# Expert weights of a mixture of experts in transfers of 4 MB (gate, up) and 2 x 2 MB (down), through five slots of 32 KB

## The chip, the cores and the metric

The kernel runs on one core of one Trainium2 chip. The metric is device time in microseconds, the median of several executions; lower is better. Profiles are of one execution each.

## The reference

A hybrid decoder block for 256 tokens of width 1024, with 16 learned tokens put in front, all in float32. Its first half is a mixer: one input projection feeds Mamba-2 heads and gated linear attention heads, and both go into one output projection. Its second half, which the change is about, is a mixture of experts: each token picks 4 of 32 experts, and an expert e computes

```
hgu = xb @ w_gate_up[e] + b_gate_up[e]        # 1024 x 2048
gate, up = split(hgu);  gate = min(gate, 7);  up = clip(up, -7, 7)
y = ((up + 1) * gate * sigmoid(1.702 * gate)) @ w_down[e] + b_down[e]   # 1024 x 1024
```

The four results of a token are summed with softmax weights, the residual is added, and a last RMS normalisation gives the output. The weights of an expert are 8 MiB (gate and up) and 4 MiB (down), so all experts have 384 MiB.

## The kernel before

The program is written out by hand, engine by engine, with semaphores between them. The mixer takes the first 260 us. Its weights pass through four ring tiles of 16 KB per partition: 11 panels of the input projection (rows of 2 KB in DRAM) and 4 parts of the output projection. `MIX_FILLS` counts these 15 loads.

The mixture of experts visits all 32 experts in order; each has 64 slots for tokens. For one expert, TensorE (PE) gathers the chosen tokens by a product with a selection matrix (`gather`, line 952; for the first expert `gather_rows`, line 943, in fp32), multiplies them with gate and up (`gate_up`, line 969), and, after clamping and sigmoid on DVE and ACT and two transposes (line 1037), with down (line 1047). The contribution of the expert before is added by `combine` (line 961) between the second and the third pair of k steps. fp32 matmuls show as two records each: the 32 matmuls of gate and up are 64 records of line 969, and the 16 of down are 32 of line 1047.

Weights come in chunks of 2 MiB, `CHUNKS = 6` per expert: four of 256 rows of gate and up (two k steps each) and two of 512 rows of down. Each chunk is one transfer, issued by SP (line 508 or 563), and lies in one of `NSLOT = 10` slots of 16 KB per partition: four in `early` (free once the mixer's buffers there are), four in the ring of the mixer, two in `last_slots`. A partition holds neighbouring rows: rows 2p and 2p + 1 of a gate-up chunk, 4p to 4p + 3 of a down chunk. So that products match, `feature_rows` picks every second feature of a token for one k step.

Each slot has a semaphore `landed`, which counts 16 per transfer; PE waits for it before it uses the chunk (`chunk_ready`). PE gives a slot back by `used` (chunks 0, 1, 2 and 4), `gu_t` (chunk 3, the end of gate and up) or `yd_t` (chunk 5, the end of down). SP waits for these in order, and refills the slot with the chunk ten places on (`next_fill`, `chunk_used`). The first ten transfers (`first_fill`) are issued while the mixer ends, each when its buffer is free. SP's one queue takes all of them in order.

The lines that matter are these:

```
gate_up_chunk(chunk(1), 1)          # waits for chunk 1, then 2 k steps
combine()
gate_up_chunk(chunk(2), 2)
w = chunk(3)...                     # waits for chunk 3
...
for i in range(4, 6):
    w = chunk(i)...                 # waits for chunk 4, then for chunk 5
```

Of the kernel before, what the change touches and what calls it, by code (L numbers as in the profile page):

```python
# [33 lines left out]
P = 128  # L34
D = 1024
KC = D // P
# [18 lines left out]
NE = 32  # L55
# [54 lines left out]
def hybrid_moe_kernel(nc, x, meta, mix_w, w_in, conv_w, conv_b, dt_bias, a_log, d_skip, ssd_w, w_up,  # L110
                      b_decay, gla_w, w_out, ffn_w, w_router, b_router, w_gu, b_gu, w_dn, b_dn, fin_w, out):
    with ExitStack() as ctx:
# [168 lines left out]
        filled = [sem(f"filled{i}") for i in range(MRING)]  # L281
        landed = [sem(f"landed{i}") for i in range(NSLOT)]
        used = sem("used")
        consts = sem("consts")
        before_g = sem("before_g")
        v_link = sem("v_link")
# [146 lines left out]
        def conv_chunk(n):  # L433

            return n - B_C + 8 if n < XS else n - XS

        slots = ([early[:, i, :] for i in range(4)] + [ring[:, (MIX_FILLS + i) % MRING, :] for i in range(MRING)]
                 + [last_slots[:, i, :] for i in range(2)])

        def chunk_source(e, i):  # L440

            if i < 4:
                return w_gu[0, bass.ds(e, 1), i * 256:(i + 1) * 256, :].rearrange("o (p k) n -> p (o k n)", p=P)
            return w_dn[0, bass.ds(e, 1), (i - 4) * 512:(i - 3) * 512, :].rearrange("o (p k) n -> p (o k n)", p=P)

        def in_first_sweep(c):

            return c % NSLOT, c // NSLOT + 1

        def first_sweep_fills(slot):  # L450

            return len([c for c in range(CHUNKS * NE) if c % NSLOT == slot])

        def key_tiles(j):

# [23 lines left out]
        def _(sp):  # L479
# [23 lines left out]
                    sp.dma_start(par_rows[r:r + n, :], src).then_inc(par_in, 16)  # L503
                    r += n

            def first_fill(c):

                sp.dma_start(slots[c], chunk_source(c // CHUNKS, c % CHUNKS)).then_inc(landed[c], 16)

            for f in range(MIX_FILLS):  # L510
                if f == 1:
                    small_loads()
                if f == NP + 1:

                    sp.wait_ge(kx_t, NCH - 1)
                    sp.dma_start(x_rows, x[0].rearrange("(t p) n -> p t n", p=P)).then_inc(x_again, 16)
                if f == NP + 2:
                    first_fill(0)
                    sp.wait_ge(o_t, 8)
                    sp.dma_start(ffnw, ffn_w.broadcast_to([P, D])).then_inc(ffnw_in, 16)  # L520
                    first_fill(1)
                    sp.wait_ge(msq_t, 1)
                    first_fill(2)
                if f >= MRING:
                    sp.wait_ge(pj_full, full(FIRST + 4 * (f - MRING + 1) - 1))
                if f < NP:
                    c = PANELS[f]
                    sp.dma_start(ring[:, f % MRING, :].rearrange("p (k n) -> p k n", k=KC),
                                 w_in[0, :, c:c + 512].rearrange("(k p) n -> p k n", p=P)).then_inc(filled[f % MRING], 16)
                else:  # L530
                    r = (f - NP) * 512
                    sp.dma_start(ring[:, f % MRING, :].rearrange("p (k n) -> p k n", k=4),
                                 w_out[0, r:r + 512, :].rearrange("(k p) n -> p k n", p=P)).then_inc(filled[f % MRING], 16)

            sp.wait_ge(z_v, 16)
# [12 lines left out]
            first_fill(8)  # L548
            first_fill(9)

            def chunk_used(e, i):

                if i in (3, 5):
                    sp.wait_ge((gu_t, yd_t)[i // 5], e + 1)
                else:
                    sp.wait_ge(used, e * 4 + (min(i, 3) + 1))
# [8 lines left out]
            with sp.Fori(0, TURNS) as r:  # L565
                for q in range(CHUNKS * TURN):
                    next_fill(r, q)
            for q in range(CHUNKS * NE - NSLOT - CHUNKS * TURN * TURNS):
                next_fill(TURNS, q)

            def sweep(p):
                with sp.Fori(0, NE) as e:
                    sp.wait_ge(done_t, p)
                    for i in range(CHUNKS):
                        chunk_used(e + (p * NE - 1), i)
                        sp.dma_start(slots[i], chunk_source(e, i)).then_inc(landed[i], 16)

            more_sweeps(sp, most_chosen(sp), sweep)
            for t in range(2):
# [70 lines left out]
        def _(pe):  # L650
# [315 lines left out]
            def gate_up(k, w, up):  # L966

                for half in range(2):
                    last = mm(bk[up][half * SLOTS:(half + 1) * SLOTS, :], xg[:, k, :],  # L969
                              w[:, k % 2, up * D + half * 512:up * D + (half + 1) * 512],  # L970
                              start=False, stop=(k == KC - 1), skip_group_check=True)
                return last

# [15 lines left out]
            def chunk_ready(r, j, i):  # L989

                slot, fill = in_first_sweep(CHUNKS * j + i)
                pe.wait_ge(landed[slot], r * (16 * CHUNKS * TURN // NSLOT) + 16 * fill)
                return slots[slot]

            def chunk_again(p, e, i):

                pe.wait_ge(landed[i], e * 16 + (p * NE * 16 + 16 * (first_sweep_fills(i) - NE + 1)))
                return slots[i]

            def gate_up_chunk(chunk, i):  # L1000

                w = chunk.rearrange("p (k n) -> p k n", k=2)
                for k in (2 * i, 2 * i + 1):
                    for up in range(2):
                        last = gate_up(k, w, up)
                last.then_inc(used, 1)

            def one_expert(e, p, chunk, final):

                pe.wait_ge(xg_rest, e + (p * NE + 1))  # L1010
                gate_up_chunk(chunk(1), 1)
                pe.wait_ge(ys_a, e + (p * (NE + 1) + 1))
                combine()
                gate_up_chunk(chunk(2), 2)
                w = chunk(3).rearrange("p (k n) -> p k n", k=2)
                for k in (6, 7):
                    last = gate_up(k, w, 0)
                last.then_inc(gate_t, 1)
# [19 lines left out]
                    last.then_inc(at_t, 1)  # L1038
                pe.wait_ge(gt_a, e + (p * NE + 1))
                down_bias()  # L1040
                for i in range(4, 6):
                    w = chunk(i).rearrange("p (k n) -> p k n", k=4)
                    for j in range(4):
                        if i == 4 and j % 2 == 0:
                            pe.wait_ge(at_v, e * 2 + (p * NE * 2 + j // 2 + 1))
                        for half in range(2):
                            last = mm(bk[2][half * SLOTS:(half + 1) * SLOTS, :], actT[:, j, i - 4, :],  # L1047
                                      w[:, j, half * 512:(half + 1) * 512],
                                      start=False, stop=(i == 5 and j == 3), skip_group_check=True)
                    last.then_inc(used if i == 4 else yd_t, 1)  # L1050
                if not final:
                    pe.wait_ge(esel_v, e + (p * NE + 2))
                    gate_up_bias()
                    pe.wait_ge(xg_a, e + (p * NE + 2))
                    gate_up_chunk(chunk(CHUNKS), 0)

            def first_experts(p, chunk):

                pe.wait_ge(late_in, 4 * 16)
                pe.wait_ge(esel_v, p * NE + 1)  # L1060
                gate_up_bias()
                if isinstance(p, int):
                    first_gather = gather_rows
                    pe.wait_ge(pick_rows_v, 1)
                else:
                    first_gather = gather
                    pe.wait_ge(pick_v, p * NE)
# [4 lines left out]
                gate_up_chunk(chunk, 0)  # L1072
                first_gather(range(4, KC)).then_inc(gath_t, 1)

            def last_sum(p):
# [3 lines left out]

            def again(p, e):  # L1080

                return lambda i: chunk_again(p, e + i // CHUNKS, i % CHUNKS)

            first_experts(0, chunk_ready(0, 0, 0))
            with pe.Fori(0, TURNS) as r:
# [821 lines left out]
```

## Time and profile before

| | us |
|---|---|
| median of 3 executions (lowest to highest) | 1196.18 (1195.45 to 1197.65) |
| the profiled execution | 1196.52 |
| its span, first to last instruction | 1194.6 |
| matmul (PE) busy | 1136.4 |
| weight loads (PEld) busy | 538.5 |
| DVE, ACT, POOL busy | 357.0, 232.6, 101.2 |
| mean granted TensorE clock | 0.996 of full speed |

PE counts as busy while matmuls run; a weight load can run beside a matmul. The page cuts the span into 40 slices of 29.9 us and gives busy tenths for each engine and for the 16 DMA engines, and the rate in GB/s. Other views used are the chain of waits that ended last, the list of groups of instructions, the timeline of one engine, and the DMA issues with the time from issue to landing.

### The profile page before, as it was taken

To read this page: it belongs to the slowest core of one execution; us is meant where nothing else is said; L and a number is where in the kernel's file an instruction comes from. 1 tells how busy PE (TensorE), PEld (TensorE's weight loads), DVE (VectorE), ACT (ScalarE), POOL (GpSimd) and SP (SyncE) were. 2 spreads that over 40 slices of the span, in tenths; PEclk is the share of its full clock that TensorE was granted. 3 is DMA by queue.
4 is the path that set the end of the run, shared out by engine and by line. 5 is a ranking of instruction groups with operands and counts; after the bars stand their busy time and mean duration, and the time that the engine had idled before them with its cause. 6 is when DMAs were issued, how large, how long until landed. Compare 5 with 4: busy or idle time off the path is not lost.

```text
span 1194.6 us, 17804 instructions
## 1 busy us (share of the span) xinstructions
PE 1136.4 (95%) x7226; PEld 538.5 (45%) x7226; DVE 357.0 (30%) x852; ACT 232.6 (19%) x476; POOL 101.2 (8%) x102
## 2 busy tenths in 40 slices
PE   7889989999999999999999999999999999999996
PEld 6789868884333333333333333333333333333332
DVE  6987785764111111111111221111111111111112
ACT  5665445553000000000000000000000000000002
POOL 3323222660000000000000000000000000000000
PEclk9999999999999999999999999999999999999999
DMA  9334426868999999999999999999999999999995
GB/s 317 114 108 142 142 107 278 312 226 334 421 428 427 427 428 429 430 427 428 428 430 429 430 427 428 428 428 430 427 428 428 430 429 428 428 428 429 428 428 225
DMA packets 46186, 439.65 MB, mean 368 GB/s; under 512 B 7035, under 2 KB 7109, under 8 KB 21574
## 3 DMA queue, kind: packets, MB, share of 16 engines
q1 hardware_dynamic: 45844, 438.22, 88.2%
q0 software_dynamic: 304, 0.92, 0.2%
q8 instruction: 26, 0.43, 0.1%
q14 instruction: 10, 0.08, 0.0%
q10 hardware_dynamic: 2, 0.00, 0.0%
HBM read 438.08 MB, written 1.05 MB: 368 GB/s over the span
## 4 chain that ended last, share of the span: by engine, by line
PE 65%; DMA 18%; DVE 9%; ACT 4%; issue 3%; POOL 0%; SPq 0%; DVEq 0%; ACTq 0%; POOLq 0%
PE bank L969 24%; PE bank L1047 16%; DMA ring<-in_w_gate_up_dram 7%; DMA early<-in_w_gate_up_dram 7%; DMA last_slots<-in_w_gate_up_dram 4%; PE bank L683 4%; PE bank L961 4%; PE bank L685 3%; PE bank L684 3%; PE bank L985 2%; PE bank L978 2%; DVE u_tmp L1803 2%; PE bank L1037 2%; PE bank L952 2%; ACT u_tmp L1310 1%
## 5 line engine op out<-in xcount | busy, mean ns | idle before, releaser
L1803 DVE TENSOR_SCALAR u_tmp<-bank 128x512 f32<-128x512 f32 x32 | 22.1, 692 | 657.1 <-PE bank L969 657.1
L969 PE MATMUL bank<-early,reg_s 128*64 128x512 f32 x832 | 186.0, 596 | 4.4 <-DMA early<-in_w_gate_up_dram 3.8
L969 PE MATMUL bank<-ring,reg_s 128*64 128x512 f32 x800 | 179.0, 597 | 3.8 <-DMA ring<-in_w_gate_up_dram 3.8
L1108 ACT ACTIVATE reg_s<-bank 128x128 f32<-128x128 f32 (+8 forms) x144 | 57.3, 421 | 352.4 <-PE bank L1047 245.9
L1310 ACT ACTIVATE u_tmp<-u_tmp 128x512 f32<-128x512 f32 x32 | 20.2, 630 | 497.8 <-DVE u_tmp L1803 497.8
L969 PEld LDWEIGHTS bank<-early,reg_s 128*64 128x64 f32 x832 | 57.2, 137 | 129.2 <-issue 117.4
L683 PE MATMUL bank<-uh,wh 128*128 128x272 f32 (+1 forms) x352 | 105.2, 299 | 9.0 <-DVE wl L1436 9.0
L969 PEld LDWEIGHTS bank<-ring,reg_s 128*64 128x64 f32 x800 | 55.4, 137 | 125.0 <-issue 117.5
L685 PE MATMUL bank<-uh,wl 128*128 128x272 f32 (+1 forms) x352 | 101.2, 288 | 0.0
L684 PE MATMUL bank<-ul,wh 128*128 128x272 f32 (+1 forms) x352 | 101.0, 287 | 0.0
L969 PE MATMUL bank<-last_slots,reg_s 128*64 128x512 f32 x416 | 93.0, 596 | 2.1 <-DMA last_slots<-in_w_gate_up_dram 2.1
L620 POOL TENSOR_TENSOR wl<-ring,wh 128x512 fp32r<-128x512 f32 x60 | 81.2, 1354 | 148.8 <-ACT wh L1108 148.6
L1047 PE MATMUL bank<-ring,reg_s 128*64 128x512 f32 x416 | 92.1, 596 | 0.0
L1047 PE MATMUL bank<-early,reg_s 128*64 128x512 f32 x416 | 92.1, 596 | 0.0
L1108 ACT ACTIVATE wh<-ring 128x512 fp32r<-128x512 f32 x120 | 69.8, 622 | 16.5 <-PE bank L685 16.5
L683 PEld LDWEIGHTS bank<-uh,wh 128*128 128x128 f32 x352 | 67.5, 192 | 11.1 <-DVE reg_c L1465 7.3
L684 PEld LDWEIGHTS bank<-ul,wh 128*128 128x128 f32 x352 | 67.2, 191 | 0.0
L685 PEld LDWEIGHTS bank<-uh,wl 128*128 128x128 f32 x352 | 67.1, 191 | 0.0
L1436 DVE TENSOR_TENSOR wl<-ring,wh 128x512 fp32r<-128x512 f32 x60 | 57.8, 963 | 31.0 <-ACT wh L1108 30.7
L961 PE MATMUL bank<-reg_s 64*128 64x512 f32 x264 | 65.6, 616 | 0.7 <-ACT reg_s L1108 0.7
L969 PEld LDWEIGHTS bank<-last_slots,reg_s 128*64 128x64 f32 x416 | 28.8, 137 | 65.1 <-issue 60.7
L1047 PEld LDWEIGHTS bank<-early,reg_s 128*64 128x64 f32 x416 | 28.7, 137 | 62.5 <-issue 62.2
(282 smaller groups left out, 1215.8 us busy)
## 6 DMA issues: line engine op xcount, KB each, us to landing
early<-in_w_gate_up_dram SPq DMA_DIRECT2D x52, 2048.0 KB, 30.3
ring<-in_w_gate_up_dram SPq DMA_DIRECT2D x50, 2048.0 KB, 31.9
ring<-in_w_down_dram SPq DMA_DIRECT2D x26, 2048.0 KB, 31.5
last_slots<-in_w_gate_up_dram SPq DMA_DIRECT2D x26, 2048.0 KB, 31.3
early<-in_w_down_dram SPq DMA_DIRECT2D x26, 2048.0 KB, 33.1
last_slots<-in_w_down_dram SPq DMA_DIRECT2D x12, 2048.0 KB, 33.8
ring<-in_w_in_dram SPq DMA_DIRECT2D x11, 2048.0 KB, 8.0
ring<-in_w_out_dram SPq DMA_DIRECT2D x4, 2048.0 KB, 8.1
```

What stands on the lines that cost most here:

```text
L620: g.tensor_tensor(halves(wl, b)[1], panel_halves(n)[1], halves(wh, b)[1].bitcast(F32), ALU.subtract).then_inc(wl_g, 1)
L683: mm(o, w0, u0, start=first, stop=False, skip_group_check=unchecked)
L684: mm(o, w0, u1, start=False, stop=False, skip_group_check=unchecked)
L685: return mm(o, w1, u0, start=False, stop=final, skip_group_check=unchecked)
L952: last = mm(bk[bank][:, k * SLOTS:(k + 1) * SLOTS], feature_rows(parts[i][:, t, :], k), pick[:, t, :], start=(t == 0 and i == 0), stop=(t ...
L961: last = mm(bk[4 + 2 * t + half][:, :], gT[r:r + SLOTS, t * P:(t + 1) * P], yS[r:r + SLOTS, :], start=False, stop=False, skip_group_check= ...
L969: last = mm(bk[up][half * SLOTS:(half + 1) * SLOTS, :], xg[:, k, :], w[:, k % 2, up * D + half * 512:up * D + (half + 1) * 512], start=Fal ...
L1047: last = mm(bk[2][half * SLOTS:(half + 1) * SLOTS, :], actT[:, j, i - 4, :], w[:, j, half * 512:(half + 1) * 512], start=False, stop=(i == ...
L1108: return a.activation(out, in_, ACT.Copy)
L1310: a.activation(sigS, gateS, ACT.Sigmoid, scale=ALPHA).then_inc(sig_a, 1)
L1436: v.tensor_tensor(halves(wl, b)[0], panel_halves(n)[0], halves(wh, b)[0].bitcast(F32), ALU.subtract).then_inc(wl_v, 1)
L1803: v.tensor_scalar(by_hidden_tile(gateS), hidden_rows(bk[0][:, :]), LIMIT, None, ALU.min).then_inc(clip_v, 1)
```

## The change

`CHUNKS` becomes 3: gate and up are two chunks of 512 rows (four k steps, 4 MiB), down is one chunk of two halves (2 MiB each). `NSLOT` becomes 5, each slot of 32 KB per partition made from two neighbouring old ones. A partition of a gate-up chunk holds rows 4p to 4p + 3, and `feature_rows` picks every fourth feature. The first ten transfers are still of 2 MiB, two per slot, at the same places in SP's order. After that a gate-up chunk is one transfer; it waits for `gu_t` or `yd_t`. A down chunk is two transfers, and each half waits for `used`, which PE now raises after the first and second pair of k steps and after the third. PE waits for a whole chunk before it uses any of it: both halves of down count on one `landed`. Only the last expert's second gate-up chunk is issued in halves, with a semaphore `last_in` for the second. The mixer's panels and the slots in its ring both move on by one tile.

```diff
-CHUNKS = 6
-NSLOT = 10
+CHUNKS = 3
+NSLOT = 5
+FIRST_FILLS = 10
...
-            slot = ring[:, (m // 4) % MRING, :]
+            slot = ring[:, (m // 4 + 1) % MRING, :]
...
-            return tokens.rearrange("p (c q k) -> p c k q", c=KC // 2, k=2)[:, k // 2, k % 2, :]
+            return tokens.rearrange("p (c q k) -> p c k q", c=2, k=4)[:, k // 4, k % 4, :]
...
+        slots = ([early[:, 2 * i:2 * i + 2, :].rearrange("p a n -> p (a n)") for i in range(2)]
+                 + [ring[:, 2 * i:2 * i + 2, :].rearrange("p a n -> p (a n)") for i in range(2)]
+                 + [last_slots[:, :, :].rearrange("p a n -> p (a n)")])
+
+        def gate_up_rows(e, g):
+
+            return w_gu[0, bass.ds(e, 1), g * 512:(g + 1) * 512, :].rearrange("o (p k) n -> p (o k) n", p=P)
+
+        def down_rows(e, half):
+
+            return w_dn[0, bass.ds(e, 1), half * 512:(half + 1) * 512, :].rearrange("o (p k) n -> p (o k) n", p=P)
...
+        def landed_by(c):
+
+            fills = range(c % NSLOT, c + 1, NSLOT)
+            return sum(32 if f < NSLOT or f % CHUNKS == 2 else 16 for f in fills)
...
-            def next_fill(r, q):
-
-                e, i = (NSLOT + q) // CHUNKS, (NSLOT + q) % CHUNKS
-                chunk_used(r * TURN + q // CHUNKS, q % CHUNKS)
-                slot = q % NSLOT
-                sp.dma_start(slots[slot], chunk_source(r * TURN + e, i)).then_inc(landed[slot], 16)
...
+            def next_fill(r, c):
+
+                slot, e, g = c % NSLOT, r * TURN + c // CHUNKS, c % CHUNKS
+                before_e, before_g = r * TURN + (c - NSLOT) // CHUNKS, (c - NSLOT) % CHUNKS
+                if g == 2:
+
+                    for half in range(2):
+                        sp.wait_ge(used, before_e * 2 + (half + 1))
+                        sp.dma_start(down_slot(slot, half), down_rows(e, half)).then_inc(landed[slot], 16)
+                    return
+                sp.wait_ge((gu_t, yd_t)[before_g - 1], before_e + 1)
+                if isinstance(r, int) and r * TURN * CHUNKS + c == CHUNKS * NE - 2:
+
+                    sp.dma_start(gate_up_slot(slot)[:, 0:2, :], gate_up_rows(e, g)[:, 0:2, :]).then_inc(landed[slot], 16)
+                    sp.dma_start(gate_up_slot(slot)[:, 2:4, :], gate_up_rows(e, g)[:, 2:4, :]).then_inc(last_in, 16)
+                    return
+                sp.dma_start(gate_up_slot(slot), gate_up_rows(e, g)).then_inc(landed[slot], 16)
...
             def one_expert(e, p, chunk, final):
 
                 pe.wait_ge(xg_rest, e + (p * NE + 1))
-                gate_up_chunk(chunk(1), 1)
+                gate_up_pair(gate_up_slot(chunk(0)), 1)
                 pe.wait_ge(ys_a, e + (p * (NE + 1) + 1))
                 combine()
-                gate_up_chunk(chunk(2), 2)
-                w = chunk(3).rearrange("p (k n) -> p k n", k=2)
+                w = gate_up_slot(chunk(1))
+                gate_up_pair(w, 2)
+                if final and isinstance(p, int):
+                    pe.wait_ge(last_in, 16)
...
-                for i in range(4, 6):
-                    w = chunk(i).rearrange("p (k n) -> p k n", k=4)
+                slot = chunk(2)
+                for h in range(2):
+                    w = down_slot(slot, h)
...
-                    last.then_inc(used if i == 4 else yd_t, 1)
+                last.then_inc(yd_t, 1)
```

## Rows read from the trace of the kernel before

**Rows 1.** The page: span, DMA in 40 slices, packets.
```profile
span 1194.6 us, 17804 instructions
...
DMA  9334426868999999999999999999999999999995
GB/s 317 114 108 142 142 107 278 312 226 334 421 428 427 427 428 429 430 427 428 428 430 429 430 427 428 428 428 430 427 428 428 430 429 428 428 428 429 428 428 225
DMA packets 46186, 439.65 MB, mean 368 GB/s; under 512 B 7035, under 2 KB 7109, under 8 KB 21574
```

**Rows 2.** Stretches: PE, PEld, DVE, ACT, POOL busy, clock, DMA share, GB/s.
```profile
22.00:26.00 4.00, 4.00 (x34) 4.00 (x33) 2.96 (x10) 2.87 (x5) 1.17 (x1) 1.00 1.06 389
1100.00:1150.00 50.00, 47.06 (x300) 17.15 (x298) 9.04 (x24) 3.94 (x9) 0.00 (x0) 1.00 1.01 428
```

**Rows 3.** The chain of waits in order of time: start, us, engine and line.
```profile
300.50 7.02 PE bank L1047 x32
...
308.54 7.02 PE bank L969 x32
315.55 1.92 PE bank L961 x8
...
328.35 7.02 PE bank L1047 x32
...
892.45 42.69 DMA early<-in_w_gate_up_dram
...
1060.14 7.04 PE bank L1047 x32
...
1118.88 7.04 PE bank L1047 x32
```

**Rows 4.** Timeline of SP: issue of the first, second, fourth, sixth and last refill.
```profile
281.56 0.35 SPq L563 DMA_DIRECT2D early<-in_w_down_dram  x1
...
287.89 0.34 SPq L563 DMA_DIRECT2D early<-in_w_down_dram  x1
...
296.83 0.33 SPq L563 DMA_DIRECT2D early<-in_w_gate_up_dram  x1
...
307.69 0.33 SPq L563 DMA_DIRECT2D ring<-in_w_gate_up_dram  x1
...
1134.72 0.47 SPq L563 DMA_DIRECT2D early<-in_w_down_dram  x1
```

**Rows 5.** The same five transfers: size, us from issue to landing.
```profile
early<-in_w_down_dram SPq DMA_DIRECT2D x1, 2048.0 KB, 7.6
...
early<-in_w_down_dram SPq DMA_DIRECT2D x1, 2048.0 KB, 8.2
...
early<-in_w_gate_up_dram SPq DMA_DIRECT2D x1, 2048.0 KB, 10.9
...
ring<-in_w_gate_up_dram SPq DMA_DIRECT2D x1, 2048.0 KB, 10.8
...
early<-in_w_down_dram SPq DMA_DIRECT2D x1, 2048.0 KB, 45.1
```

**Rows 6.** Timeline of PE at the end: last expert's transposes, down product.
```profile
1173.65 0.44 PE L1025 MATMUL bank<-ident,reg_s 128*128 128x128 f32 x2
...
1176.90 7.09 PE L1047 MATMUL bank<-early,reg_s 128*64 128x512 f32 x32
```

**Rows 7.** Groups by shape: count, busy us, mean ns, idle us before.
```profile
L952 PEld LDWEIGHTS bank<-reg_s,tables 128*128 128x128 bf16 x496 | 44.7, 98 | 0.0
...
L807 PEld LDWEIGHTS bank<-reg_s,reg_r 128*128 128x128 f32 x48 | 7.2, 190 | 1.4 <-issue 1.0
...
L943 PEld LDWEIGHTS bank<-reg_s,reg_m 128*128 128x128 f32 x32 | 3.9, 196 | 1.6 <-DVE reg_s L1773 0.8 <-issue 0.8
...
L1751 DVE TENSOR_REDUCE sq<-reg_m 128x64 bf16<-128x256 f32 x1 | 0.6, 592 | 0.0
...
L1749 DVE TENSOR_TENSOR reg_m<-expert_no,sq 128x256 f32<-128x256 f32 x1 | 0.4, 426 | 0.0
```

More of the change, by code:

```diff
@@ L435, in conv_chunk, with gate_up_slot, down_slot @@
             return n - B_C + 8 if n < XS else n - XS
[L437 to L452, printed above, removed]
+        slots = ([early[:, 2 * i:2 * i + 2, :].rearrange("p a n -> p (a n)") for i in range(2)]
[5 more added lines that the diff above has]
+            return w_dn[0, bass.ds(e, 1), half * 512:(half + 1) * 512, :].rearrange("o (p k) n -> p (o k) n", p=P)
+        def gate_up_slot(slot):
+            return slots[slot].rearrange("p (k n) -> p k n", k=4)
+        def down_slot(slot, half):
+            return slots[slot][:, half * SLOT:(half + 1) * SLOT].rearrange("p (k n) -> p k n", k=4)
+        def landed_by(c):
+            fills = range(c % NSLOT, c + 1, NSLOT)
+            return sum(32 if f < NSLOT or f % CHUNKS == 2 else 16 for f in fills)
         def key_tiles(j):
@@ L504, in small_loads, with first_fill @@
                     r += n
-            def first_fill(c):
-                sp.dma_start(slots[c], chunk_source(c // CHUNKS, c % CHUNKS)).then_inc(landed[c], 16)
+            def first_fill(q):
+                c, half = q // 2, q % 2
+                e, g = c // CHUNKS, c % CHUNKS
+                if g < 2:
+                    sp.dma_start(gate_up_slot(c)[:, 2 * half:2 * half + 2, :],
+                                 gate_up_rows(e, g)[:, 2 * half:2 * half + 2, :]).then_inc(landed[c], 16)
+                else:
+                    sp.dma_start(down_slot(c, half), down_rows(e, half)).then_inc(landed[c], 16)
             for f in range(MIX_FILLS):
@@ L527, in _ @@
                     c = PANELS[f]
-                    sp.dma_start(ring[:, f % MRING, :].rearrange("p (k n) -> p k n", k=KC),
+                    sp.dma_start(ring[:, (f + 1) % MRING, :].rearrange("p (k n) -> p k n", k=KC),
                                  w_in[0, :, c:c + 512].rearrange("(k p) n -> p k n", p=P)).then_inc(filled[f % MRING], 16)
@@ L531, in _ @@
                     r = (f - NP) * 512
[L532 removed]
+                    sp.dma_start(ring[:, (f + 1) % MRING, :].rearrange("p (k n) -> p k n", k=4),
                                  w_out[0, r:r + 512, :].rearrange("(k p) n -> p k n", p=P)).then_inc(filled[f % MRING], 16)
@@ L549, in _ @@
             first_fill(9)
[L551 to L556, printed above, removed]
-            def next_fill(r, q):
-                e, i = (NSLOT + q) // CHUNKS, (NSLOT + q) % CHUNKS
-                chunk_used(r * TURN + q // CHUNKS, q % CHUNKS)
-                slot = q % NSLOT
-                sp.dma_start(slots[slot], chunk_source(r * TURN + e, i)).then_inc(landed[slot], 16)
[L565 to L569, printed above, removed]
+            def next_fill(r, c):
[12 more added lines that the diff above has]
+                sp.dma_start(gate_up_slot(slot), gate_up_rows(e, g)).then_inc(landed[slot], 16)
+            with sp.Fori(0, TURNS - 1) as r:
+                for c in range(NSLOT, NSLOT + CHUNKS * TURN):
+                    next_fill(r, c)
+            for c in range(NSLOT, CHUNKS * (NE - TURN * (TURNS - 1))):
+                next_fill(TURNS - 1, c)
             def sweep(p):
@@ L573, in sweep @@
                     sp.wait_ge(done_t, p)
-                    for i in range(CHUNKS):
-                        chunk_used(e + (p * NE - 1), i)
-                        sp.dma_start(slots[i], chunk_source(e, i)).then_inc(landed[i], 16)
+                    sp.wait_ge(used, e * 2 + p * NE * 2)
+                    sp.dma_start(gate_up_slot(0), gate_up_rows(e, 0)).then_inc(landed[0], 16)
+                    sp.wait_ge(gu_t, e + p * NE)
+                    sp.dma_start(gate_up_slot(1), gate_up_rows(e, 1)).then_inc(landed[1], 16)
+                    sp.wait_ge(yd_t, e + p * NE)
+                    for half in range(2):
+                        sp.dma_start(down_slot(2, half), down_rows(e, half)).then_inc(landed[2], 16)
             more_sweeps(sp, most_chosen(sp), sweep)
@@ L987, in down_bias, with chunk_ready, chunk_again, gate_up_pair @@
                 last.then_inc(db_t, 1)
[L989 to L1003, printed above, removed]
+            def chunk_ready(r, j, g):
+                c = CHUNKS * j + g
+                slot = c % NSLOT
+                pe.wait_ge(landed[slot], r * 64 + landed_by(c))
+                return slot
+            def chunk_again(p, e, g):
+                per, total = (16, 16, 32)[g], landed_by(max(c for c in range(CHUNKS * NE) if c % NSLOT == g))
+                pe.wait_ge(landed[g], e * per + (p * NE * per + (total - NE * per + per)))
+                return g
+            def gate_up_pair(w, pair):
+                for k in (2 * pair, 2 * pair + 1):
                     for up in range(2):
                         last = gate_up(k, w, up)
-                last.then_inc(used, 1)
+                if pair < 2:
+                    last.then_inc(used, 1)
             def one_expert(e, p, chunk, final):
                 pe.wait_ge(xg_rest, e + (p * NE + 1))
-                gate_up_chunk(chunk(1), 1)
+                gate_up_pair(gate_up_slot(chunk(0)), 1)
                 pe.wait_ge(ys_a, e + (p * (NE + 1) + 1))
                 combine()
-                gate_up_chunk(chunk(2), 2)
-                w = chunk(3).rearrange("p (k n) -> p k n", k=2)
+                w = gate_up_slot(chunk(1))
+                gate_up_pair(w, 2)
+                if final and isinstance(p, int):
+                    pe.wait_ge(last_in, 16)
                 for k in (6, 7):
@@ L1054, in one_expert @@
                     pe.wait_ge(xg_a, e + (p * NE + 2))
-                    gate_up_chunk(chunk(CHUNKS), 0)
+                    gate_up_pair(gate_up_slot(chunk(CHUNKS)), 0)
             def first_experts(p, chunk):
@@ L1071, in first_experts @@
                 pe.wait_ge(xg_a, p * NE + 1)
-                gate_up_chunk(chunk, 0)
+                gate_up_pair(gate_up_slot(chunk), 0)
                 first_gather(range(4, KC)).then_inc(gath_t, 1)
```

11 lines of the change are left out of this document (6 added, 5 removed).

## The prediction

> **What bounds the kernel now.** First the page: matmul is busy for 95% of 1194.6 us, but the DMA line stands at 9 (at 421 to 430 GB/s) from the twelfth slice to the last but one [rows 1]. Two resources look full, so the share does not tell which one sets the end. The chain of waits does [rows 3]. Early in the mixture of experts it runs through PE alone: one expert's down product starts at 300.50 and the next at 328.35, a pace of 27.85 us. From 892.45 on it steps through DMA, and down products two experts apart start at 1060.14 and 1118.88, so 29.37 us per expert. That is the time of 12 MiB at 428 GB/s, the rate of the stretch 1100 to 1150 [rows 2]. So PE lives off a stock at first, has used it up after some twenty experts, and from then on the weight stream sets the end. At PE's pace alone the last down product would start at 300.50 + 31 x 27.85 = 1163.9, not at 1176.9 [rows 3, 6]: PE becomes the bound only if the stream got 13 us faster.
>
> The end is therefore three things: when the stream first runs without gaps, what a unit of 2 MiB takes in it, and what PE still does after the last landing. The transfers' rows give all three. Landing is issue plus the listed time [rows 4, 5]: 289.2, 296.1, 307.7, 318.5 for the first, second, fourth and sixth refill, and 1134.72 + 45.1 = 1179.8 for the last (the 182nd). From the sixth to the last there are 176 units, (1179.8 - 318.5)/176 = 4.894 us each, without a gap. A transfer that finds an idle queue lands after 7.6 us, so 2.7 us more than its data.
>
> **The change, part by part.** Loads before 281 us, the order in which slots are given back, bias and activation work keep their number and times; the two ring shifts (+1 panel, +1 slot) cancel. That part costs nothing.
>
> *Start of the stream.* The first two refills are still two halves (issued 281.56 and 287.89). Then the change lets go: where one 2 MiB refill left ahead of 296.83 and one at it, there is now one of 4 MiB at 296.83, after the whole second chunk is consumed, and the next of 4 MiB at 307.69, after the down product [rows 4]. A 4 MiB unit of data takes 2 x 4.894 - 0.07 = 9.72 us (below). First: 296.83 + 2.7 + 9.72 = 309.3. Its data end near 307.9 and the next transfer needs part of its 2.7 us to begin (about half, an estimate), so the queue runs dry once more and the second lands at 307.69 + 2.7 + 9.72 = 320.1. That is again six units, against 318.5 before: +1.6 us. From there issues keep ahead: the next expert's first chunk gives back its halves at 308.54 + 3.5 = 312 and 315.6, its second at 315.6 + 1.92 + 7.02 = 324.5 [rows 3], and the data queued by then last until 328. Bounds: +0.5 if the second follows without a gap, +2.2 if other traffic falls on them.
>
> *A unit in the full stream.* The packet count [rows 1] fits one packet per partition row: 46186 less 21574 under 8 KB leaves 24612, and 192 weight transfers x 128 partitions are 24576. So a unit is 8 packets of 16 KB on each of 16 DMA engines. The input projection's panels have rows of 2 KB, 64 packets per engine, and go at 389 GB/s [rows 2], 5.39 us per 2 MiB. 56 packets more cost 0.50 us: 8.9 ns each. A gate or up transfer of 4 MiB with 32 KB per partition has 8 packets in place of 16 and saves 8 x 8.9 ns = 71 ns. Of 60 gate-up refills two are in the term above and the very last is still issued as two halves: 57 x 71 ns = -4.0 us. No row shows a packet of 32 KB; bounds 0 (if large packets already hide their overhead) and -8 (if a packet of 16 KB costs twice what the slope from 2 KB gives). I take the slope, the only row that varies the packet.
>
> *The wait before the last down product.* Before, the first down half could start while the second was landing: PE starts at 1176.90, 2.9 us ahead of the last landing at 1179.8 [rows 4 to 6]. Now both halves count on one semaphore, which PE waits for before any of the 32 matmuls. Nothing is queued beside them; combine, normalisation and store all stand behind. Is PE there by then? Chunk one of the last expert lands four units (19.58 us) before the end; from it 7.02 (four k) + 1.92 (combine) + 7.02 + 3.25 (from 1173.65 to 1176.90) = 19.21 us [rows 3, 6], so the landing is last: +2.9 us, at most +3.5 if PE trails. In earlier experts the same wait costs nothing: from the landing of the second chunk an expert takes 27.85 - 7.02 - 1.92 = 18.9 us of PE and the next first chunk lands 19.5 us later.
>
> *The gather's reads.* A slot now holds four neighbouring rows per partition, so TensorE's stationary operand for the gather is read at a step of four elements in place of two. From the second expert on it is bf16 (98 ns a load, [rows 7]), 8 bytes apart; L943 reads at 8 bytes already, in fp32, at 196 ns against 190 for a contiguous L807. So I put bf16 at 0; PE has 29.37 - 27.85 = 1.5 us per expert to spare against the stream, 32 ns for each of the 48 loads. The first expert's gather (L943, 32 loads) is fp32 and goes to a step of 16 bytes. By the nearest row (8 bytes) that costs 0. But the reduction L1751, which reads each element 128 bytes from the last, takes 592 ns for 256 elements where L1749 takes 426 with near ones: 0.65 ns more per element. 128 elements x 0.65 = 83 ns, x 32 loads = 2.7 us, all of it ahead of the second refill's release, with the stream idle, so it shifts the whole stream. Bounds 0 and 32 x 196 ns = 6.3. I take 2.7, because at 16 bytes as at 128 no two reads fall close together.
>
> The Trainium skill (SBUF — State Buffer, section SBUF: two separate sides, with its note on cachelines under Door 1) says that SBUF lines hold 16 bytes, that two hits per line are needed for the full rate, and that each step to a new line is paid for. By it 8 bytes are free, as L943's row agrees, and 16 bytes are not; By the rule the 2.7 stays in the sum; by L943's row alone it would go.
>
> *Waits, issues.* Fewer of both on SP (0.33 us an issue, hidden behind a queue tens of us deep): 0.
>
> **Sum**, on the profiled execution (span 1194.6, 1196.5 in all, 0.3 above the median of 1196.18): +1.6 - 4.0 + 2.9 + 2.7 = +3.2 us. On the median 1199.4, a slowdown of 0.27%.
>
> **Rivals.** (A) *The 16-byte step is free.* For it: 196 against 190 ns at 8 bytes; against it: L1751. The sum without 2.7 is +0.5, 1196.7: no change that can be measured, which here means within 0.2% (2.4 us). This is the case on the other side. (B) *Large packets save nothing*, because at 16 KB the overhead is already covered. For it: the slope comes from 2 KB rows; against: 56 packets did cost 0.50 us. The 4.0 falls away: 1203.4, or 1200.7 together with A. (C) *Each transfer has a fixed cost of its own in the full queue.* Panel and expert transfers are equal in number per byte, so the rows cannot tell it from the data's own time. It decides from 57 x 98 ns on (then the total falls under -2.4); at 100 ns more per merge the time is 1193.7. Against: evenly spaced landings of 4.894 us leave little that is not data. (D) *The change doesn't make 32 KB packets*: if the transfer's inner run is one row, gate and up go in 8 KB and down in 4 KB packets. 16 packets more per engine for 59 gate-up transfers and 24 more for 62 down halves, at 8.9 ns, are 8.4 + 13.2; with 1.7, 2.9 and 2.7 that is +29, 1225. Both sides are contiguous over four rows, so I think it unlikely.
>
> **Chances.** Forecast (steps paid, packets save) 0.43; A 0.27; B 0.13; C 0.12; D 0.04; 0.01 left over. Of the forecast a quarter may end within 0.2%, of A nearly all. Slower by over 0.2%: 0.33 + 0.12 + 0.04 = 0.49; within: 0.10 + 0.26 + 0.02 = 0.38; faster: 0.13. The range takes in B's 1203.4 and C's 1193.7: 1193.5 to 1203.5. Forecast's own: 1198 to 1201.
>
> **What would show it.** Landings of two 4 MiB transfers near 309 and 320 (plus 3 if the step is paid); 16 KB packets down to about 9000 and as many fewer in all; 29.2 to 29.3 us per expert in the late part; L943's loads near 280 ns; the last down product starting at its transfer's landing, not ahead of it. It is wrong if the late pace stays at 29.37 (B) or falls under 29.1 (C), if L943 stays at 196 (A), if PE is found waiting inside the first twenty experts, or if packets below 16 KB multiply (D).

## The result and the profile after

The changed kernel takes 1206.51 us in the median of four runs (1203.44 to 1207.35), the kernel before 1196.43: a ratio of 1.0075, 95% interval 1.0061 to 1.0089. The forecast was 1199.4 with a range up to 1203.5: slower was right, by how much was not. The profiled execution is the shortest of the four (1203.44 us, span 1201.5, 6.9 more than before). The readings here account for its 6.9 us, not for the 10.1 between the medians.

The page after (span, DMA in 40 slices, packets), beside [rows 1]:

```profile
span 1201.5 us, 17513 instructions
...
GB/s 322 114 100 141 141 106 294 302 232 266 378 429 430 429 430 435 428 435 431 427 434 432 425 434 434 423 434 434 423 435 433 423 435 433 424 434 434 423 428 189
DMA packets 37690, 439.64 MB, mean 366 GB/s; under 512 B 6091, under 2 KB 6165, under 8 KB 20630
...
early<-in_w_gate_up_dram SPq DMA_DIRECT2D x24, 4096.0 KB, 33.0
```

37690 - 20630 = 17060 packets of 8 KB and more, where there were 24612: one 32 KB packet per partition of a 4 MiB transfer. The eleventh slice, where the stream starts, fell from 421 to 378 GB/s.

PE's timeline after (start, us, engine and line), first expert and end; the row at 1115.61 is the second gate-up unit of the third expert from the end:

```profile
274.51 4.00 PE L967 MATMUL bank<-reg_s,reg_m 128*128 128x64 f32 x16
278.44 6.20 PE L993 MATMUL bank<-early,reg_s 128*64 128x512 f32 x16
284.57 3.95 PE L967 MATMUL bank<-reg_s,reg_m 128*128 128x64 f32 x16
289.18 3.65 PE L993 MATMUL bank<-early,reg_s 128*64 128x512 f32 x16 [0.66 <-ACT reg_s L1137]
...
1115.61 7.09 PE L993 MATMUL bank<-ring,reg_s 128*64 128x512 f32 x32 [0.61 <-DMA ring<-in_w_gate_up_dram]
...
1183.96 7.09 PE L1076 MATMUL bank<-early,reg_s 128*64 128x512 f32 x32 [0.20 <-DMA early<-in_w_down_dram]
```

L967 is the fp32 gather, L993 gate and up, L1076 down. Before, the gather's two groups took 2.10 us each and both pairs of gate and up 3.65; the first of each:

```profile
275.69 2.10 PE L943 MATMUL bank<-reg_s,reg_m 128*128 128x64 f32 x16
277.71 3.65 PE L969 MATMUL bank<-early,reg_s 128*64 128x512 f32 x16
```

Weight loads after, by shape (count, busy us, mean ns), beside [rows 7]:

```profile
L976 PEld LDWEIGHTS bank<-reg_s,tables 128*128 128x128 bf16 x496 | 51.0, 116 | 0.0
...
L967 PEld LDWEIGHTS bank<-reg_s,reg_m 128*128 128x128 f32 x32 | 7.6, 328 | 1.6 <-DVE reg_s L1802 0.8 <-issue 0.8
```

Stretches after (busy times, granted clock, DMA share, GB/s), as [rows 2]:

```profile
274.00:278.00 4.00, 4.00 (x23) 3.49 (x16) 1.31 (x8) 1.64 (x3) 0.00 (x0) 0.85 0.98 418
278.00:282.00 4.00, 4.00 (x13) 1.42 (x14) 0.00 (x0) 0.00 (x0) 0.00 (x0) 0.50 0.21 86
282.00:286.00 4.00, 4.00 (x16) 1.96 (x13) 0.00 (x0) 0.00 (x0) 0.00 (x0) 0.80 0.21 41
...
300.00:350.00 50.00, 49.41 (x316) 18.27 (x314) 9.36 (x26) 4.54 (x10) 0.00 (x0) 1.00 0.96 398
```

Behind sixteen loads of some 330 ns the granted clock is 0.50, the lower level (1.2 GHz), from 278 to 282 us, and the first pair's products take 6.20 us for 3.65. Two such stretches before:

```profile
270.00:274.00 4.00, 4.00 (x12) 2.60 (x12) 2.38 (x12) 1.23 (x4) 0.00 (x0) 0.57 0.98 418
...
278.00:282.00 4.00, 4.00 (x22) 1.57 (x18) 0.00 (x0) 0.00 (x0) 0.00 (x0) 1.00 0.20 82
```

So that execution had a drop too (0.57 from 270 to 274 us), but ahead of its gather; from 274 to 298 us its clock was 1.00.

Issues after, and us to landing, as [rows 4, 5]:

```profile
284.85 8.51 SPq L575 DMA_DIRECT2D early<-in_w_down_dram  x2
301.96 0.33 SPq L583 DMA_DIRECT2D early<-in_w_gate_up_dram  x1
312.91 0.33 SPq L583 DMA_DIRECT2D ring<-in_w_gate_up_dram  x1
...
329.92 0.33 SPq L583 DMA_DIRECT2D last_slots<-in_w_gate_up_dram  x1
341.24 0.34 SPq L583 DMA_DIRECT2D early<-in_w_gate_up_dram  x1
```
```profile
early<-in_w_gate_up_dram SPq DMA_DIRECT2D x1, 4096.0 KB, 13.3
ring<-in_w_gate_up_dram SPq DMA_DIRECT2D x1, 4096.0 KB, 12.3
...
last_slots<-in_w_gate_up_dram SPq DMA_DIRECT2D x1, 4096.0 KB, 15.9
early<-in_w_gate_up_dram SPq DMA_DIRECT2D x1, 4096.0 KB, 14.8
early<-in_w_down_dram SPq DMA_DIRECT2D x1, 2048.0 KB, 41.7
```

The chain of waits late in the stream, as [rows 3]; the last row is the wait for the transfer behind the last down product:

```profile
922.16 7.04 PE bank L1076 x32
...
1039.00 7.04 PE bank L1076 x32
...
1142.24 41.67 DMA early<-in_w_down_dram
```

**Where the 6.9 us came from.** From the gather's start to the first 4 MiB issue it is 301.96 - 274.51 = 27.45 us, before 296.83 - 275.69 = 21.14: +6.3, of which 3.75 are the two gather groups and 2.55 the slower first pair. This gather starts 1.2 earlier, so the issue moves by 5.1. (Over all traces of this case the start lies between 274.1 and 276.6 us, and no run tests why.) The sixth unit lands at 312.91 + 12.3 = 325.2 for 318.5: +6.7, so the coarser release adds 1.6. From there to the last landing (1183.9) are 858.7 us for 861.3: -2.6. The pace is (1039.00 - 922.16)/4 = 29.21 us per expert for 29.37. But the six units from 325.2 to 356.0 (341.24 + 14.8) take 30.8 us, 1.6 more than at that pace. From the last landing to the end it is 17.6 us for 14.8: +2.8. Sum: 6.7 - 2.6 + 2.8 = 6.9.

### The profile page after: what moved, and what is told of

The parts are those of the page before. It is cut to its first block, busy times and chain, and to the rows that moved or that the text cites. A ratio compares the mean times of both kernels' runs of the same rounds, so it can differ in the third digit from the quotient of the medians.

```text
span 1201.5 us, 17513 instructions
## 1 busy us (share of the span) xinstructions
PE 1145.0 (95%) x7226; PEld 551.9 (46%) x7226; DVE 356.9 (30%) x852; ACT 232.7 (19%) x476; POOL 101.0 (8%) x102
## 2 busy tenths in 40 slices
DMA packets 37690, 439.64 MB, mean 366 GB/s; under 512 B 6091, under 2 KB 6165, under 8 KB 20630
## 4 chain that ended last, share of the span: by engine, by line
PE 64%; DMA 20%; DVE 8%; ACT 4%; issue 2%; POOL 0%; DVEq 0%; ACTq 0%; SPq 0%; POOLq 0%
PE bank L993 24%; PE bank L1076 15%; DMA early<-in_w_gate_up_dram 7%; DMA ring<-in_w_gate_up_dram 7%; PE bank L707 4%; PE bank L709 3%; PE bank L708 3%; DMA early<-in_w_down_dram 3%; PE bank L985 3%; DMA last_slots<-in_w_gate_up_dram 3%; PE bank L1009 2%; PE bank L1002 2%; PE bank L976 2%; DVE u_tmp L1832 1%; PE bank L1065 1%
## 5 line engine op out<-in xcount | busy, mean ns | idle before, releaser
L993 PE MATMUL bank<-early,reg_s 128*64 128x512 f32 x832 | 187.0, 602 | 5.0 <-DMA early<-in_w_gate_up_dram 4.3
L993 PE MATMUL bank<-ring,reg_s 128*64 128x512 f32 x800 | 177.2, 595 | 4.8 <-DMA ring<-in_w_gate_up_dram 4.8
L993 PEld LDWEIGHTS bank<-early,reg_s 128*64 128x64 f32 x832 | 57.9, 138 | 130.7 <-issue 118.7
L993 PEld LDWEIGHTS bank<-ring,reg_s 128*64 128x64 f32 x800 | 57.0, 137 | 123.2 <-issue 117.3
L993 PE MATMUL bank<-last_slots,reg_s 128*64 128x512 f32 x416 | 92.1, 595 | 2.2 <-DMA last_slots<-in_w_gate_up_dram 2.2
L1076 PE MATMUL bank<-early,reg_s 128*64 128x512 f32 x416 | 92.1, 595 | 0.2 <-DMA early<-in_w_down_dram 0.2
L1076 PE MATMUL bank<-ring,reg_s 128*64 128x512 f32 x416 | 92.1, 595 | 0.0
L1465 DVE TENSOR_TENSOR wl<-ring,wh 128x512 fp32r<-128x512 f32 x60 | 56.8, 946 | 30.9 <-ACT wh L1137 30.8
L993 PEld LDWEIGHTS bank<-last_slots,reg_s 128*64 128x64 f32 x416 | 29.6, 137 | 63.7 <-issue 60.9
L1076 PEld LDWEIGHTS bank<-early,reg_s 128*64 128x64 f32 x416 | 28.7, 137 | 62.8 <-issue 61.7
```

Source lines behind the costliest of these rows:

```text
L1465: v.tensor_tensor(halves(wl, b)[0], panel_halves(n)[0], halves(wh, b)[0].bitcast(F32), ALU.subtract).then_inc(wl_v, 1)
```

## Experiments

Medians, and ratios to the kernel before on the same chip with 95% intervals. The runs were made on several chips, so runs of different chips are compared by their ratios; the ratios are those on record, not quotients of the medians:

| run | median us | ratio |
|---|---|---|
| e1 first rows as before | 1199.62 | 1.0026 (1.0016 to 1.0036) |
| e2 before, 16-byte step alone | 1202.49 | 1.0045 (1.0032 to 1.0058) |
| e4 as e1, two transfers of 16 KB packets | 1202.83 | 1.0054 (1.0041 to 1.0067) |
| e5 as e1, one transfer of 16 KB packets | 1203.86 | 1.0059 (1.0046 to 1.0072) |
| e6 as e1, last expert in halves | 1199.85 | 1.0024 (1.0011 to 1.0037) |
| e7 as e1, first two refills in halves | 1197.72 | 1.0018 (1.0007 to 1.0028) |
| e8 = e6 + e7 | 1196.33 | 1.0003 (0.9994 to 1.0012) |
| e9 before, gather twice | 1211.74 | 1.0123 (1.0107 to 1.0138) |
| e10 as e8, bf16 parts in order | 1196.88 | 1.0006 (0.9994 to 1.0019) |
| e11 changed kernel, bf16 parts in order | 1205.99 | 1.0077 (1.0062 to 1.0092) |
| e12 changed kernel again | 1206.51 | 1.0088 (1.0071 to 1.0104) |
| e13 as e8, last two experts in halves | 1195.74 | 0.9988 (0.9978 to 0.9999) |
| e14 = e13 + parts in order | 1195.71 | 0.9987 (0.9976 to 0.9998) |
| e15 as e13, last four in halves | 1197.52 | 1.0003 (0.9993 to 1.0013) |
| e16 as e13, first six refills in halves | 1194.00 | 0.9978 (0.9969 to 0.9987) |

**The first gather.** Theory: its loads and the clock behind them are what the forecast lacked. Rival: the stream or the tail. e1 keeps the first expert's rows as they were, e2 gives the kernel before the 16-byte step alone (the first expert's features are then mixed up), e12 is the changed kernel, e9 lengthens the gather without a longer step.

```diff
 e1, first_fill:
+                if e == 0 and g < 2:
+                    rows = w_gu[0, 0, (2 * g + half) * 256:(2 * g + half + 1) * 256, :]
+                    sp.dma_start(..., rows.rearrange("(p k) n -> p k n", p=P))...
 e1 and e2, gather_rows (e1: c=4, k=2; e2: c=2, k=4):
-  feature_rows(xw[:, t, :], k)
+  first_feature_rows(xw[:, t, :], k)
 e9, gather_rows:
-                for k in ks:
+                for k in [k for k in ks for _ in range(2)]:
```

> The changed kernel, but the first expert's gate and up chunks keep the old layout (two neighbouring rows per partition), so that its fp32 gather reads at a step of two elements again. Theory (the 16-byte step of 32 weight loads and the clock that falls with it make up most of the loss): loads of that gather back at 196 ns, its two halves at 2.1 us each, second chunk given back near 296.8 us as before, and the time falls by 5 us against the changed kernel's fastest run or more: 1196.4 + 1.5 (later refills) + 2.9 (wait before the last down product) - 2.6 (larger packets) = 1198.2. Rival (the coarser slots cost the time): no more than 2 us better than the changed kernel, 1203 to 1206.

> The kernel before, with one change: the first expert's gather reads the tokens at a step of four elements (its features then don't match the weights, so the first expert's part of the output is not the reference's). Theory: weight loads 196 to 328 ns, each half of the gather 1.9 us longer, granted clock at half in part of it, the refills 5 us later and the end too: 1201.5, up to 1206 where the clock stays low longer. Rival (the step is not what costs): 1196.4.

> The changed kernel itself, for its clock: theory (the granted clock drops because of the long loads of the fp32 gather): in this profile, too, the clock is under 0.8 within 275 to 295 us and one of the first expert's two first groups of gate/up products takes over 5 us instead of 3.65. Rival (the drops fall anywhere by chance): no drop there, both groups at 3.65 us and a span some 2.5 us shorter. Time as before, 1206.5.

> The kernel before with each pair of products of the first expert's gather issued twice (same bank, same result), at its 8-byte step: 32 more loads of some 131 ns, 4.2 us of TensorE time in the same two places as the slow loads, but with twice the products in it. Theory: the granted clock falls because the loads at a 16-byte step leave the array with few columns to multiply; here it stays at 1.00, the products of the first pair take 3.65 us, and the time is 1196.8 + 4.2 = 1201.0 at most. Rival: any lengthening of the gather lowers the clock: the pair takes over 5 us and the time is 1202.5, as with the 16-byte step alone.

PE's timeline of e1, then of e12, then of e9:

```profile
276.09 2.10 PE L975 MATMUL bank<-reg_s,reg_m 128*128 128x64 f32 x16
278.12 3.65 PE L1001 MATMUL bank<-early,reg_s 128*64 128x512 f32 x16
```
```profile
274.07 4.00 PE L967 MATMUL bank<-reg_s,reg_m 128*128 128x64 f32 x16
277.99 5.04 PE L993 MATMUL bank<-early,reg_s 128*64 128x512 f32 x16
282.96 3.95 PE L967 MATMUL bank<-reg_s,reg_m 128*128 128x64 f32 x16
287.57 5.35 PE L993 MATMUL bank<-early,reg_s 128*64 128x512 f32 x16 [0.66 <-ACT reg_s L1137]
```
```profile
276.40 3.98 PE L943 MATMUL bank<-reg_s,reg_m 128*128 128x64 f32 x32
280.31 3.65 PE L969 MATMUL bank<-early,reg_s 128*64 128x512 f32 x16
283.90 3.98 PE L943 MATMUL bank<-reg_s,reg_m 128*128 128x64 f32 x32
288.54 5.35 PE L969 MATMUL bank<-early,reg_s 128*64 128x512 f32 x16 [0.66 <-ACT reg_s L1108]
...
432.73 4.98 PE L969 MATMUL bank<-early,reg_s 128*64 128x512 f32 x16 [3.04 <-issue]
```

With the old rows the groups are back at 2.10 and 3.65 us, and the kernel is some 6.9 us faster (1199.62 for 1206.51; ratio 1.0026 for 1.0075 and, in e12, 1.0088); the step alone costs the kernel before 5.7 (1202.49 for 1196.80 beside it). In all five profiles with a gather of 4 us (after, e2, e9, e11, e12) a pair of the first expert is slow and the clock falls under 0.8 between 275 and 295 us; in none of the twelve with 2.10 us does it fall there (before and e7 have a drop ahead of the gather, from 270 to 274 us, the other ten none from 262 to 294). In e9 the loads have the old step, so the longer step is not needed for the drop: here it comes behind a second gather group of 4 us at the old step. The first pair keeps 3.65 us:

```profile
290.00:294.00 4.00, 4.00 (x16) 1.23 (x14) 4.00 (x4) 2.59 (x3) 0.00 (x0) 0.74 0.16 70
```

The 15 us that e9 loses say nothing on the gather: at five places, one in each five experts, TensorE stands for some 3 us with nothing waited for, as at 432.73, the instruction queue moves 1.16 MB for 0.43, and TensorE never waits for a weight transfer again. Why the added instructions bring that about was not tested.

**Packets or transfers.** Theory: the size of a packet saves time. Rival (C): the number of transfers does.

```diff
 e4, next_fill, as e1 with:
-  sp.dma_start(gate_up_slot(slot), gate_up_rows(e, g))...
+  (two dma_starts, of [:, 0:2, :] and [:, 2:4, :])
 e5, as e1: the longest run of one descriptor set to 16384 bytes
```

> As the run with the first expert's old layout, but each gate-up refill of 4 MiB goes out as two transfers of 2 MiB with 16 KB packets, issued one behind the other at the same point. Theory (a packet of 32 KB or a merged transfer saves some 45 to 71 ns per refill): 2.6 to 4 us slower than with one transfer, 1201 to 1202; down products in the late part 29.37 us apart in place of 29.21. Rival (size doesn't matter in a full queue): the same time as with one transfer, 1198.2.

> As the run with the first expert's old layout: gate-up refills are still one transfer of 4 MiB, but its runs are cut to packets of 16 KB. If the saving is per packet: as slow as the two transfers, 1201 to 1202, packets back near 46000. If it is per transfer: as fast as one transfer of 32 KB packets, 1198.2.

The chain of waits of e1, of e4, then of e5; the two rows of each are four experts apart:

```profile
917.49 7.04 PE bank L1084 x32
...
1034.37 7.04 PE bank L1084 x32
```
```profile
920.94 7.04 PE bank L1088 x32
...
1038.41 7.04 PE bank L1088 x32
```
```profile
921.04 7.04 PE bank L1084 x32
...
1038.51 7.04 PE bank L1084 x32
```

(1038.41 - 920.94)/4 = 29.37 us per expert in e4, the pace of before; e5 has the same, in one transfer. e1 has 29.22. It is 4.2 us faster than e5, from which only the packets differ, and 3.2 faster than e4. So packets of 32 KB save time, and merging transfers of 16 KB packets does not (e5 is no faster than e4).

**Whole units at both ends.** Theory: whole units cost 1.6 us at the start and 2.9 at the end. Rival: what TensorE does ends as late as the stream anyway.

```diff
 e6, last expert (e13: last two, e15: last four): each second half on a semaphore of its own
+  sp.dma_start(<second half>).then_inc(second, 16)
+  pe.wait_ge(second, 16)              # ahead of the second half's products
 e7, refills 6 and 7 (e16: 6, 7, 9, 10, 12, 13):
+  sp.wait_ge((early_a, early_d)[i], before_e + 1)   # first half used
+  sp.dma_start(<first half>)...
+  sp.wait_ge((gu_t, yd_t)[i], before_e + 1)
+  sp.dma_start(<second half>)...
 e10, e11, e14: parts[i] written in the gather's order, so its bf16 loads step by one element
```

> The kernel with the first expert's rows laid out as before (median 1199.62) and beside it the last expert's first gate/up unit and its down rows waited for by halves, as the kernel before does at the end. Theory: the whole units at the end cost the 2.9 us of the prediction, because the last down product starts only when the last of 4 MiB has landed; by halves it has its first half done by then, and what is left is one half, 3.6 us: about 1196.7, with the down product's first half ahead of the last landing. Rival: TensorE's own chain (last gate/up pair, activation, transposes) ends as late as the last landing, so the halves are worth 0.2 to 0.5 us: about 1199.2.

> The kernel with the first expert's rows laid out as before (median 1199.62) and beside it the first two 4 MiB refills issued as halves, each released when TensorE has used that half. Theory: the coarser release at the start of the stream holds 1.5 us: about 1198.1, with the sixth unit landed 1.5 us earlier. Rival: what is queued already keeps the DMA engines fed over the start and the halves bring nothing: 1199.6.

> First expert's rows as before, start and tail both by halves, 4 MiB in one transfer of 32 KB packets everywhere between. Theory (start 1.5, tail 2.9, packets keep their 3.2): about 1195.2, 1.6 us faster than the kernel before. Rival, in which the tail is bound by TensorE's chain: about 1197.8, no faster than before.

> Start and tail by halves (1196.33), and the three bf16 parts of the token rows stored in the order in which the gather reads them, so that its loads step by one element instead of four. Theory: in the kernel with halves TensorE's chain is the last to end (its down product starts at 1176.21 us with no wait for a DMA, and the stream's rate has fallen off by 1175), so the 3 us that larger packets save in the stream are hidden behind it, and the slower loads of the bf16 gather (118 ns for 98) are on the path, not beside it as predicted; with loads at 98 ns or less TensorE gains 0.08 us or more an expert, 2.5 us over 31 experts, and the time is about 1193.5. Rival: the stream still binds, or the strided splitting on VectorE and ScalarE delays the second expert by as much: 1196.3.

> The changed kernel with the bf16 parts in the gather's order and nothing else. Theory: there the stream's last landing releases the last down product (0.20 us of wait, TensorE's chain 0.2 us ahead), so faster bf16 loads are worth 0 in an execution without clock drops on the path, and up to 1.5 us where TensorE's chain is late by one: 1206.5 to 1205. Rival (the bf16 loads are a cost of the change): 2.5 us, 1204.0.

The changed kernel raises `used` behind the first and second pair of k steps alone, so e7 adds a signal behind the third and one behind the first down half. In its trace the sixth unit lands at 307.66 + 9.9 = 317.6 us, in e1's at 308.18 + 12.3 = 320.5; counted from the start of each gather that is 2.5 us earlier, and 0.9 earlier than before, so such a landing is good to about 1 us. The ratio falls from 1.0026 to 1.0018, which the intervals do not separate.

The last expert's halves alone bring nothing clear of the noise (e6 against e1). PE's timeline of e8 shows why; the rows are two of its last waits for a weight transfer, the second the very last, and the last down product:

```profile
1108.81 7.09 PE L1017 MATMUL bank<-ring,reg_s 128*64 128x512 f32 x32 [0.61 <-DMA ring<-in_w_gate_up_dram]
...
1138.02 7.09 PE L1017 MATMUL bank<-early,reg_s 128*64 128x512 f32 x32 [0.70 <-DMA early<-in_w_gate_up_dram]
...
1176.21 7.09 PE L1112 MATMUL bank<-early,reg_s 128*64 128x512 f32 x32
```

For the last 38.2 us before its down product TensorE waits for no transfer: it began the unit of 1138 us when all 4 MiB had landed, and stays behind by what it could have used earlier. My own explanation of that, that the slower bf16 loads are on the path, fell: in e10 and e11 they are 98 ns again and the time is that of e8 and e12 within the intervals; TensorE still waits at each unit's landing. Halves for the last two experts test whether whole units hold it:

> Start and tail by halves (1196.33), and now the units of the last two experts, not of the last alone, waited for by halves. Theory: in the kernel with halves TensorE last waits for a whole 4 MiB unit at 1138.02 us and then works 38.2 us with no wait for a DMA, while the 16 MiB behind that unit take 39 us to land; whole units hold TensorE back by the half unit that it could have used earlier, 3.5 us of products, and that hides what the larger packets save. With the units of expert 30 by halves too, TensorE is 3.5 us further on, the last down product starts near 1172.7, its second half waits for nothing or for the landing near 1175.5, and the time is about 1192.8, 3.6 us faster than the kernel before. Rival: the stream's end already binds and 1 us at most is to be had, 1195.5; or another unit further up holds the chain in the same way, 1196.3.

> The same, and beside it the bf16 parts in the gather's order (loads of 98 ns for 118). Theory: TensorE is then held by landings to within a half unit of the end, so 0.08 us an expert is worth 0.2 us at most over the last two: 1192.6. Rival (TensorE's pace over all experts sets the end): 2.5 us under the kernel with the last two experts in halves.

> As with the last two experts by halves (ratio 0.9988 to the kernel before), now the last four. Theory: whole units hold TensorE back by up to 3.5 us at the last one that it waits for, and over every expert behind it TensorE wins back what its pace is shorter than the stream's, some 29.2 - 27.9 = 1.3 us; two more experts by halves move the last down product forward by another 1.3 to 2.6 us until the stream's own end (about 1175) binds: a ratio of 0.996 to 0.998. Rival (the end of the stream binds already): 0.9988, no change.

PE's timeline of e13, the same two places:

```profile
1110.37 7.09 PE L1015 MATMUL bank<-ring,reg_s 128*64 128x512 f32 x32 [0.61 <-DMA ring<-in_w_gate_up_dram]
...
1176.51 7.09 PE L1110 MATMUL bank<-early,reg_s 128*64 128x512 f32 x32
```

From this unit to the last down product it is 68.35 us in the changed kernel (1183.96 - 1115.61), 67.40 in e8 and 66.14 in e13. So halves are worth 0.95 us for the last expert and 1.3 for the one before, not the 3.5 of the theory: the last wait for a whole unit only moves up, to 1110.37 (a unit that came 1.6 us later in this execution than in e8's). In the medians the step from e8 to e13 is 0.15%, and the intervals overlap; e14 is like e13. e15 did not go on from there. Its last waits are for halves, the last at 1171.62, where the stream binds, and that stream was no faster than the one before. Two things set it apart from e13: its halves are transfers of 16 KB packets again, now for four experts, and TensorE's loop over five experts runs one turn less, with the rest written out. The stretch 300 to 350 of e13, then of e16, shows where e13's stream loses:

```profile
300.00:350.00 50.00, 49.69 (x278) 17.05 (x276) 5.88 (x18) 2.87 (x6) 0.00 (x0) 1.00 0.98 408
```
```profile
300.00:350.00 50.00, 49.70 (x282) 17.20 (x281) 6.22 (x19) 3.53 (x8) 0.00 (x0) 1.00 1.01 424
```

> Tail by halves for the last two experts (ratio 0.9988), and at the start not two but six 4 MiB refills by halves (those of experts 2, 3 and 4). Theory: behind the two first refills the stream runs dry again where whole units wait for TensorE: in that kernel's trace 324 to 342 us move at 339, 415, 448, 393, 328 and 355 GB/s in 3 us steps, 380 on the mean against 431, which is 2.1 us of stream lost; by halves this stretch runs at 425 to 431, the end comes 1 to 2 us earlier and the ratio is 0.997. Rival: the loss is only moved on to the next whole unit, or TensorE's chain from 1110 us on binds: 0.9988 again.

Before, this stretch ran at 424 GB/s; 408 is 50 x 16/424 = 1.9 us of stream. With six refills by halves it is 424 again, the last down product starts at 1174.83, and e16 takes 1194.00 us, 2.6 less than the kernel before beside it (1196.56), with an interval that excludes 1. Against e13 that is 0.1%, and the two intervals overlap a little. It keeps 32 KB packets in the middle of the stream and 2 MiB units where TensorE and the stream wait for one another. Why e15 is no faster than e8 is not settled.

## Why the prediction was wrong

- *The gather's step* failed, and most. Put at 83 ns a load from a VectorE row, it measured 328 - 196 = 132 ns, 3.75 us in the two groups for 2.7. The clock, which no term held, added 2.55 in this execution (3.1 in e12). Together 6.3 for 2.7, on a path with the stream idle. That 6.3 is also the term's upper bound is chance: the bound doubled the load and knew no clock. The Trainium skill (SBUF — State Buffer, Door 1, its note on cachelines) wants two hits in a line of 16 bytes for the full rate; a step of four fp32 elements gives one, and the loads agree (328 ns for 196). The same note counts strides up to 4 fp32 and 8 bf16 elements as free, and that the loads do not bear out: 328 ns at four fp32 elements, and 116 for 98 at four bf16. The measurement decides; the slower bf16 loads cost no time that e11 shows.
- *Start of the stream*: +1.6 predicted, 1.6 measured. "From there issues keep ahead" failed: the queue thins out again up to 356 us, 1.6 us that no term held; in e16 that stretch is back at the rate of before.
- *A unit in the full stream*: the pace of 29.21 us per expert is the forecast one, and the 3.2 us to e4 and 4.2 to e5 lie either side of its -4.0. In the total only -2.6 is seen, because of the 1.6.
- *Before the last down product*: +2.9 predicted, 2.8 measured, and in part by luck. The landing did come last, by 0.20 us; but with the last expert by halves TensorE's own way is only 0.95 us shorter. "In earlier experts the same wait costs nothing" failed: halves for the expert before give another 1.3 (67.40 to 66.14).
- *bf16 loads at 0*, *fewer issues at 0*: right in time. Rival A is refuted by e2, B by e1 against e5, C by e5 against e4, D by the packet count. (A slip that nothing rests on: the DMA line stands at 9 from the eleventh slice, whose rate is the 421 GB/s, not from the twelfth.)
- The range ended at B's 1203.5. The gather at its upper bound of 6.3 us alone (3.2 + 3.6 = 6.8, 1203.0) was inside it, and so was the profiled execution. The median of 1206.51 is 3.1 us above that one, which the readings here do not explain.

The other runs of the changed kernel, up to 1207.35 and 1209.2, go with a lower mean granted clock (0.988 for 0.993). They have no trace, so which products were slow in them is open. The trace of e11 (1206.06 us, 0.990) shows one possible place: its last down product took 8.68 us for 7.09. By e1 the first expert's layout, with all that comes of it, is worth some 6.9 of the 10.1 us between the medians.

## What to carry over

A layout made for the weights sets the step at which the other operand is read: price that read on the engine that does it, and at the place where nothing hides it. A larger unit saves in the middle of a stream, and costs where the consumer gives units back just in time and where it must wait for a whole one; keep small units there. Of a TensorE stretch that gets slower, ask also what the clock does behind it, and whether the wide products there are on the path.

## What the runs showed of the hardware

The granted clock fell where a group of the gather took 4 us (16 loads of 330 ns, or 32 of 196 ns), in five traces of five, and not where it took 2.1, and the wide products that followed ran 1.4 to 2.6 us longer. Drops fall elsewhere too: in e1 it was 0.75 from 1180 to 1185 us and the last down product, which nothing hides, took 8.67 us in place of 7.09. A weight load of 128x128 took 196 ns in fp32 at a step of 8 bytes and 328 at 16; in bf16 98 at a step of 4 bytes and 116 at 8. A packet of 32 KB saves over one of 16 KB, transfer for transfer the same: 29.37 (e5) to 29.22 us (e1) for 12 MiB of which 8 are in such packets.
